# Two elementwise steps moved to GpSimd, a transposition moved, and the last sums and stores divided anew in a three-branch residual block

## The chip, the cores and the metric

The kernel runs on the 8 cores of one Trainium2 chip. Each core computes 128 of the 1024 positions of the sequence on its own and reads all the weights; no data pass between cores. The metric is the time of the slowest core in device microseconds, the median over several executions. The profile is that of one execution, on its slowest core.

## The reference, cut to what matters

```python
u = rmsnorm(x, norm_g)
(b_a, c_a, xin_a, z_a, val_b, gate_b, z_b, q_x, z_x, g_a, g_b, g_x) = split(u @ w_in)   # 12 x 1024 columns
ya = (silu(z_a) * b_a * causal_dwconv3(c_a * xin_a)) @ w_out_a
yb = (silu(z_b) * silu(layernorm(causal_dwconv31(val_b * sigmoid(gate_b)) + bias))) @ w_out_b
yx = (silu(z_x) * softmax(q k^T / 16) v) @ w_out_x          # k, v from rmsnorm(mem) @ w_kv, 4 heads
h  = x + (sigmoid(g_a)*ya + sigmoid(g_b)*yb + sigmoid(g_x)*yx) @ w_o
return rmsnorm(h, final_g)
```

Everything is float32, with 1024 model columns, 1024 positions, and 256 rows of memory.

## The kernel before, in words

Each product is made from split operands. A float32 matrix is divided into a high part in the type fp32r and a low part, the difference; a product is then high x high + low x high + high x low, three matmuls. The weights come as 72 chunks of 128 x 2048 (1 MB each) in the fixed order `CHUNK_ORDER`. For a chunk, SyncE loads it into one of the `raw` slots, ScalarE rounds it into `w_hi` (L547, four slots), VectorE subtracts and writes `raw_low`, `raw_low_after_a` or `raw_low_after_taps` (L784, `split_to`), and TensorE uses it in 8 matmuls with the high part and 4 with the low one (L1081, L1082, L1087). One tile of 512 output columns takes two chunks, (kind, n, 0) and (kind, n, 1), n being the half of the 1024 columns. The last chunks are `g_b`(1,1), `out_x`, `out_b` and `o`, the last one in the order (0,0), (1,0), (0,1), (1,1).

No scheduler is used. Each engine has its own program, executed in the order in which it is written, and semaphores join them. `split_to(c)` on VectorE means: write the low parts up to chunk c now. The steps that the change touches are, in the order of VectorE's program:

- `y_b_lo` (L801, called behind `split_to(end_of("g_b", 1))`): the low part of branch B's gated rows, from `conv_b` and `y_b_hi`, in two halves. ScalarE writes `y_b_hi` at L710. TensorE waits for both halves of `y_b_lo` before the first chunk of `out_b`.
- `join_x(n)`: L1009 multiplies the product of `out_x` (in PSUM) by the gate, in place in `sig_g_x`; L1013 adds it to `merged`, which already holds branch A's share.
- `merge_b(n)`: L1025 and L1029 do the same for branch B. After that, TensorE turns `merged` (`turn_rows`, L1162, four transpositions into the PSUM tensor `turn`), ScalarE rounds it into `merged_hi` (L723) and VectorE writes `merged_lo` (L801).
- The product with `w_o`: `part("o", 0, h)` makes columns 0 to 511, `last_tile(h)` columns 512 to 1023 in two quarters of 256. TensorE's order is `out_b`(1,0), first turn, `out_b`(1,1), `o`(0,0), second turn, `last_tile(0)`, `o`(0,1), `last_tile(1)`.
- The tail: for the three column ranges `RESID_COLS` (512, 256, 256), VectorE adds the product to the residual `x_res` (L1053) and multiplies by the gain (L1056), and ScalarE squares with a running sum (L730). Then VectorE adds the three sums (L1058), ScalarE takes the root (L733), VectorE the reciprocal (L1060), and each of the two scales one half of `out_rows` (L1063, L737). SyncE stores the halves.

GpSimd only makes the identity matrix at the start (L507, L509).

Of the kernel before, what the change touches and what calls it, by code (L numbers as in the profile page):

```python
# [15 lines left out]
P = 128  # L16
D = 1024
# [14 lines left out]
EPS = 1e-6  # L32
# [104 lines left out]
WARM_UP = 19  # L137

# [12 lines left out]
def build(nc, x_own, x_halo, mem, weights, params, norm_gains, final_g, out):  # L151
# [3 lines left out]
    with ctx:  # L155
# [95 lines left out]
        out_squares = sbuf("out_squares", [P, D], at=at)  # L251
# [19 lines left out]
        out_total = stat[:, 31:32]  # L271
# [188 lines left out]
        out_summed = sem("out_summed")  # L460
# [4 lines left out]
        out_stored = sem("out_stored")  # L465

        block = ctx.enter_context(nc.Block())

        @block.sync
        def _(sp):  # L470
            def load(c):
                slot, before, _ = RAW_PLACES[c]
                if before is not None:
                    sp.wait_ge(chunk_done, before + 1)
                elif slot == RAW_SLOTS:

                    sp.wait_ge(b_turned, 2)
                elif slot > RAW_SLOTS:

                    sp.wait_ge(ln_squares_summed, 1)  # L480
                sp.dma_start(raw_chunk(c), weights[c]).then_inc(raw_loaded[slot], 16)

            sp.dma_start(x_res[:], x_own).then_inc(own_loaded, 16)
            sp.dma_start(halo_rows[0:HALO, :], x_halo).then_inc(halo_loaded, 16)
            sp.dma_start(gains[:], norm_gains).then_inc(gain_loaded, 16)

            sp.dma_start(raw[:, 0, first_half], weights[0][:, first_half]).then_inc(first_half_loaded, 16)
            sp.dma_start(raw[:, 0, second_half], weights[0][:, second_half]).then_inc(raw_loaded[0], 16)
            for c in range(1, MEMORY_AT):
                load(c)  # L490
            for b in range(MB):
                sp.dma_start(mem_rows[:, b, :], mem[b * P:(b + 1) * P, :]).then_inc(mem_loaded[b], 16)
            load(MEMORY_AT)
            sp.dma_start(param[:], params).then_inc(param_loaded, 16)
            for c in range(MEMORY_AT + 1, CHUNKS):
                load(c)

            sp.wait_ge(pv_done, 1)
            sp.dma_start(final_gain[:], final_g.to_broadcast([P, D])).then_inc(final_loaded, 16)
            for n in (1, 0):  # L500
                sp.wait_ge(out_ready[n], 1)
                sp.dma_start(out[:, half(n)], out_rows[:, half(n)]).then_inc(out_stored, 16)
            sp.wait_ge(out_stored, 2 * 16)

        @block.gpsimd
        def _(pool):
            nc.gpsimd.memset(ident[:], 0.0).then_inc(ident_done, 1)  # L507
            pool.wait_ge(ident_done, 1)
            nc.gpsimd.affine_select(out=ident[:], in_=ident[:], compare_op=ALU.not_equal, fill=1.0, base=0,  # L509
                                    pattern=[[-1, P]], channel_multiplier=1).then_inc(ident_done, 1)  # L510

        @block.scalar
        def _(act):
# [214 lines left out]
            for i, cols in enumerate(RESID_COLS):  # L728
# [3 lines left out]
            act.wait_ge(out_summed, 1)  # L732
            act.activation(out_rootms, out_total, ACT.Sqrt, scale=1.0 / D, bias=eps[:]).then_inc(out_root, 1)  # L733

            act.wait_ge(out_gained, 1)
            act.wait_ge(out_rstd_done, 1)
            act.activation(out_rows[:, half(0)], out_rows[:, half(0)], ACT.Copy, scale=out_rstd).then_inc(out_ready[0], 1)  # L737

        @block.vector
        def _(dve):  # L740
# [260 lines left out]
            for n in range(2):  # L1001
                low_part(flat(y_b_lo, n), flat(conv_b, n), flat(y_b_hi, n), y_b_hi_done, n + 1, y_b_lo_done)
# [3 lines left out]
            def join_x(n):  # L1006
# [4 lines left out]
                dve.wait_ge(gated_x, n + 1)  # L1011
                dve.wait_ge(gated_a, n + 1)
                dve.tensor_tensor(merged[:, half(n)], merged[:, half(n)], sig_g_x[:, half(n)],  # L1013
                                  ALU.add).then_inc(joined_x, 1)
# [33 lines left out]
            for i, cols in enumerate(RESID_COLS):  # L1048
                if i == 0:
                    dve.wait_ge(chunk_done, end_of("o", 0) + 1)  # L1050
                else:
                    dve.wait_ge(last_quarters_done, i)
                dve.tensor_tensor(x_res[:, cols], last_quarter(i - 1) if i else one_bank("o", 0), x_res[:, cols],  # L1053
                                  ALU.add).then_inc(resid_done, 1)
                dve.wait_ge(resid_done, i + 1)
                dve.tensor_tensor(out_rows[:, cols], x_res[:, cols], final_gain[:, cols], ALU.mult).then_inc(out_gained, 1)  # L1056
            dve.wait_ge(out_squared, len(RESID_COLS))
            dve.tensor_reduce(out_total, out_sumsq, AX.X, ALU.add).then_inc(out_summed, 1)  # L1058
# [3 lines left out]
            dve.wait_ge(out_gained, len(RESID_COLS))  # L1062
            dve.tensor_scalar(out_rows[:, half(1)], out_rows[:, half(1)], out_rstd, None, ALU.mult).then_inc(out_ready[1], 1)  # L1063

        @block.tensor
        def _(pe):
# [98 lines left out]
            def last_tile(h):  # L1165

                c = CHUNK_AT["o", 1, h]
                for q in range(2):
                    pe.wait_ge(hi_done, SPLIT_AT[c] + 1)
# [217 lines left out]
            pe.wait_ge(merged_done, 2)  # L1387
            turn_rows(merged, 1).then_inc(merged_turned, 1)
# [58 lines left out]
```

## Time and profile before

| | |
|---|---|
| Time, median of 3 runs | 282.18 us (281.74 to 298.94) |
| The profiled execution | 282.43 us, its span on the slowest core 280.6 us |
| Spans of the eight cores | 279.6 to 280.6 us |
| Busy: TensorE | 268.1 us (96%) |
| Busy: TensorE's weight loads | 234.6 us (84%) |
| Busy: VectorE | 245.8 us (88%), 285 instructions |
| Busy: ScalarE | 222.8 us (79%) |
| Busy: GpSimd | 0.7 us (0%), 6 instructions |
| TensorE's granted clock | 0.998 of full speed, mean of core 0 |
| DMA | 78.66 MB, 280 GB/s over the span |
| Shares of the chain of waits that ended last | VectorE 37%, TensorE 25%, ScalarE 23%, issue 10%, DMA 3% |

The busy share of an engine is a mean over stages with different limits. The chain of waits is followed back from the last instruction; it goes through whatever released each step. Since the profile is one execution, and 0.25 us above the median of the runs, differences are taken against its own time of 282.43 us.

The page's line for the DMA engines, in 40 slices of 7 us each, tenths busy: the four last slices stand at 9, 0, 0 and 2.

```profile
DMA  6999999999976988899999999688999999999002
```

### The profile page before, as it was taken

How to read it: one execution, taken by the hardware profiler on the slowest of the kernel's cores; microseconds unless marked ns; L12 is line 12 of the kernel's file. 1: busy time of each engine (PE TensorE's matmuls, PEld its weight loads, DVE VectorE, ACT ScalarE, POOL GpSimd, SP SyncE). 2: the span in 40 equal slices, each digit the busy share in tenths (PEclk: the TensorE clock that was granted, in tenths of full speed). 3: DMA queues.
4: the chain of work that ended last, by engine and by line, in shares of the span. 5: the costliest groups of instructions: out<-in, count | busy, mean ns of one | idle time of the engine just before them, and what ended most of it. 6: DMA issues, size and time to landing. Idle time of an engine off the chain costs nothing.

```text
span 280.6 us, 4166 instructions; the slowest of 8 cores (279.6 to 280.6 us)
## 1 busy us (share of the span) xinstructions
PE 268.1 (96%) x1586; PEld 234.6 (84%) x1586; DVE 245.8 (88%) x285; ACT 222.8 (79%) x342; POOL 0.7 (0%) x6
## 2 busy tenths in 40 slices
PE   8989999999999999999999999998999999998991
PEld 8879999899998888899999878775788888885791
DVE  3276988898999999899899999999996987999973
ACT  4567999799999969677999496759997977865363
POOL 1000000000000000000000000000000000000000
PEclk9999999999999999999999999999999999999999
DMA  6999999999976988899999999688999999999002
GB/s 156 356 320 336 348 347 333 353 326 328 291 224 177 271 256 264 234 279 314 286 301 320 313 327 344 214 264 239 301 320 347 335 340 353 342 341 311 28 0 75
DMA packets 11728, 78.66 MB, mean 280 GB/s; under 512 B 1439, under 2 KB 1567, under 8 KB 2621
## 3 DMA queue, kind: packets, MB, share of 16 engines
q1 hardware_dynamic: 11709, 78.41, 87.0%
q8 instruction: 12, 0.20, 0.3%
q14 instruction: 7, 0.06, 0.1%
HBM read 77.88 MB, written 0.52 MB: 279 GB/s over the span
## 4 chain that ended last, share of the span: by engine, by line
DVE 37%; PE 25%; ACT 23%; issue 10%; DMA 3%; SPq 0%; DVEq 0%; ACTq 0%
DVE raw_low L784 17%; ACT tap_products L533 10%; ACT w_hi L547 7%; PE main L1117 6%; PE main L1123 5%; DVE conv_b L757 4%; PE main L1087 4%; DMA raw<-weights 3%; PE main L1081 3%; PE main L1082 3%; DVE conv_b L773 3%; DVE raw_low_after_a L784 2%; DVE conv_a L908 1%; ACT conv_b L527 1%; DVE u_parts L826 1%
## 5 line engine op out<-in xcount | busy, mean ns | idle before, releaser
L784 DVE TENSOR_TENSOR raw_low<-raw,w_hi 128x2048 fp32r<-128x2048 f32 x57 | 129.2, 2286 | 4.4 <-ACT w_hi L547 4.4
L547 ACT ACTIVATE w_hi<-raw 128x2048 fp32r<-128x2048 f32 x57 | 108.1, 1915 | 7.7 <-PE main L1087 7.6
L533 ACT ACTIVATE tap_products<-glu,param 128x128 f32<-128x128 f32 x152 | 47.4, 406 | 7.9 <-DVE conv_b L757 7.9
L1081 PE MATMUL main<-w_hi,u_parts 128*128 128x512 f32 x128 | 51.4, 401 | 0.0
L1082 PE MATMUL main<-w_hi,u_parts 128*128 128x512 f32 x128 | 50.5, 395 | 0.0
L1087 PE MATMUL main<-raw_low,u_parts 128*128 128x512 f32 x120 | 33.2, 398 | 1.5 <-DVE raw_low L784 1.5
L1134 PEld LDWEIGHTS main<-u,raw 128*128 128x128 f32 x256 | 29.2, 191 | 0.4
L1134 PE MATMUL main<-u,raw 128*128 128x130 f32 x256 | 29.3, 275 | 0.0
L1087 PEld LDWEIGHTS main<-raw_low,u_parts 128*128 128x128 f32 x120 | 22.2, 188 | 7.9 <-DVE raw_low L784 2.9
L1082 PEld LDWEIGHTS main<-w_hi,u_parts 128*128 128x128 f32 x128 | 24.1, 188 | 5.2
L1081 PEld LDWEIGHTS main<-w_hi,u_parts 128*128 128x128 f32 x128 | 24.1, 188 | 5.1
L773 DVE SCALAR_TENSOR_TENSOR conv_b<-glu,param,conv_b 128x128 f32<-128x128 f32 x88 | 25.4, 346 | 1.8
L757 DVE TENSOR_TENSOR conv_b<-conv_b,tap_products 128x1024 f32<-128x1024 f32 x19 | 23.2, 1222 | 1.8 <-ACT tap_products L533 1.0
L1117 PE MATMUL main<-u_parts,w_hi 128*128 128x316 f32 x128 | 20.5, 311 | 1.2 <-DVE u_parts L826 1.1
L1117 PEld LDWEIGHTS main<-u_parts,w_hi 128*128 128x128 f32 x128 | 18.6, 188 | 1.6 <-DVE u_parts L826 1.1
L1123 PE MATMUL main<-u_parts,raw_low 128*128 128x158 f32 x128 | 15.4, 273 | 0.6 <-DVE raw_low L801 0.6
L1123 PEld LDWEIGHTS main<-u_parts,raw_low 128*128 128x128 f32 x128 | 15.1, 191 | 0.8 <-DVE raw_low L801 0.8
L1148 PE MATMUL main<-mem_hi,w_hi 128*128 128x256 f32 x64 | 15.4, 281 | 0.0
L1149 PE MATMUL main<-mem_lo,w_hi 128*128 128x256 f32 x64 | 15.4, 281 | 0.0
L1081 PE MATMUL main<-w_hi,mem_hi 128*128 128x512 f32 x32 | 12.6, 395 | 0.0
L1082 PE MATMUL main<-w_hi,mem_lo 128*128 128x512 f32 x32 | 12.6, 395 | 0.0
L1149 PEld LDWEIGHTS main<-mem_lo,w_hi 128*128 128x128 f32 x64 | 12.1, 189 | 0.1
(204 smaller groups left out, 389.2 us busy)
## 6 DMA issues: line engine op xcount, KB each, us to landing
raw<-weights SPq DMA_DIRECT2D x65, 1024.0 KB, 9.3
raw_after_a<-weights SPq DMA_DIRECT2D x3, 1024.0 KB, 14.7
raw_after_taps<-weights SPq DMA_DIRECT2D x3, 1024.0 KB, 16.2
raw<-weights SPq DMA_DIRECT2D x2, 512.0 KB, 8.7
mem_rows<-mem SPq DMA_DIRECT2D x2, 512.0 KB, 22.4
x_res<-x_own SPq DMA_DIRECT2D x1, 512.0 KB, 3.6
final_gain<-final_g SPq DMA_DIRECT2D x1, 512.0 KB, 17.1
out<-out_rows SPq DMA_DIRECT2D x2, 256.0 KB, 2.4
```

Of the source, the lines that this page charges most:

```text
L533: act.activation(tap_products[:, tap % 2, c, :], window, ACT.Copy, scale=weight).then_inc(tap_multiplied, 1)
L547: act.activation(w_hi[:, m % SPLIT_SLOTS, :], raw_chunk(n), ACT.Copy).then_inc(hi_done, 1)
L757: dve.tensor_tensor(conv_b[:], conv_b[:], tap_products[:, tap % 2, :, :], ALU.add).then_inc(tap_added, 1)
L773: dve.scalar_tensor_tensor(out=conv_b[:, c, :], in0=glu[:, c, tap:tap + TOK], scalar=param[:, at:at + 1], in1=conv_b[:, c, :], op0=ALU.mul ...
L784: dve.tensor_tensor(w_lo(n), raw_chunk(n), w_hi[:, m % SPLIT_SLOTS, :].bitcast(F32), ALU.subtract).then_inc(lo_done, 1)
L1081: pe.matmul(into, rows_hi[:, at, rows], hi, start=at == 0, stop=False)
L1082: pe.matmul(into, rows_lo[:, at, rows], hi, start=False, stop=False)
L1087: last = pe.matmul(into, rows_hi[:, at, rows], lo, start=False, stop=at == KB - 1)
L1117: pe.matmul(into, w_hi[:, slot, cols], u_parts[:, at, :], start=at == 0, stop=False)
L1123: last = pe.matmul(into, w_lo(c)[:, cols], u_hi[:, at, :], start=False, stop=at == KB - 1)
L1134: last = pe.matmul(into[:, b, :], raw_chunk(c)[:, cols], u[:, at, :], start=at == 0 and b == 0, stop=at == KB - 1 and b == PAIR - 1)
L1149: pe.matmul(into, hi, mem_lo[:, at, :], start=False, stop=False)
```

## The change

1. GpSimd makes both halves of `y_b_lo`, with the same subtraction.
2. GpSimd makes the joining adds of branch x (`merged` + `sig_g_x`), one for each half. VectorE keeps the products.
3. TensorE does the second turn of `merged` between the two quarters of `last_tile(0)`, not ahead of it.
4. VectorE makes the squares and their sum of the last 256 columns in one instruction that starts from 1024 x EPS. It also adds the first two sums and divides them by 1024 ahead of time, and that goes into the root as its bias.
5. VectorE scales and SyncE stores columns 384 to 1023; ScalarE scales columns 0 to 383 and stores them from its own queue.

```diff
+ACT_COLS = 384
@@ sync
-            for n in (1, 0):
-                sp.wait_ge(out_ready[n], 1)
-                sp.dma_start(out[:, half(n)], out_rows[:, half(n)]).then_inc(out_stored, 16)
-            sp.wait_ge(out_stored, 2 * 16)
+            sp.wait_ge(out_ready[1], 1)
+            sp.dma_start(out[:, ACT_COLS:D], out_rows[:, ACT_COLS:D]).then_inc(out_stored, 16)
+            sp.wait_ge(out_stored, 16)
@@ gpsimd
+            for n in range(2):
+                pool.wait_ge(y_b_hi_done, n + 1)
+                pool.tensor_tensor(flat(y_b_lo, n), flat(conv_b, n), flat(y_b_hi, n).bitcast(F32),
+                                   ALU.subtract).then_inc(y_b_lo_done, 1)
+            for n in range(2):
+                pool.wait_ge(gated_x, n + 1)
+                pool.wait_ge(gated_a, n + 1)
+                pool.tensor_tensor(merged[:, half(n)], merged[:, half(n)], sig_g_x[:, half(n)],
+                                   ALU.add).then_inc(joined_x, 1)
@@ scalar
-            for i, cols in enumerate(RESID_COLS):
+            for i, cols in enumerate(RESID_COLS[:2]):
...
-            act.wait_ge(out_summed, 1)
-            act.activation(out_rootms, out_total, ACT.Sqrt, scale=1.0 / D, bias=eps[:]).then_inc(out_root, 1)
-
+            act.wait_ge(out_base_done, 1)
+            act.wait_ge(last_squared, 1)
+            act.activation(out_rootms, out_sumsq[:, 2:3], ACT.Sqrt, scale=1.0 / D, bias=out_base).then_inc(out_root, 1)
             act.wait_ge(out_gained, 1)
             act.wait_ge(out_rstd_done, 1)
-            act.activation(out_rows[:, half(0)], out_rows[:, half(0)], ACT.Copy, scale=out_rstd).then_inc(out_ready[0], 1)
+            act.activation(out_rows[:, 0:ACT_COLS], out_rows[:, 0:ACT_COLS], ACT.Copy, scale=out_rstd).then_inc(out_ready[0], 1)
+            act.wait_ge(out_ready[0], 1)
+            act.dma_start(out[:, 0:ACT_COLS], out_rows[:, 0:ACT_COLS]).then_inc(left_stored, 16)
+            act.wait_ge(left_stored, 16)
@@ vector
-            for n in range(2):
-                low_part(flat(y_b_lo, n), flat(conv_b, n), flat(y_b_hi, n), y_b_hi_done, n + 1, y_b_lo_done)
...
-                dve.wait_ge(gated_x, n + 1)
-                dve.wait_ge(gated_a, n + 1)
-                dve.tensor_tensor(merged[:, half(n)], merged[:, half(n)], sig_g_x[:, half(n)],
-                                  ALU.add).then_inc(joined_x, 1)
...
+            resid(0, chunk_done, end_of("o", 0) + 1, one_bank("o", 0))
+            gained(0)
+            resid(1, last_quarters_done, 1, last_quarter(0))
+            gained(1)
+            dve.wait_ge(out_squared, 2)
+            dve.tensor_scalar(out_base, out_sumsq[:, 0:1], out_sumsq[:, 1:2], 1.0 / D, op0=ALU.add,
+                              op1=ALU.mult).then_inc(out_base_done, 1)
+            resid(2, last_quarters_done, 2, last_quarter(1))
+            dve.tensor_tensor_reduce(last_squares[:], x_res[:, RESID_COLS[2]], x_res[:, RESID_COLS[2]], 1.0, D * EPS, ALU.mult,
+                                     ALU.add, out_sumsq[:, 2:3]).then_inc(last_squared, 1)
+            gained(2)
             dve.wait_ge(out_root, 1)
             dve.reciprocal(out_rstd, out_rootms).then_inc(out_rstd_done, 1)
             dve.wait_ge(out_rstd_done, 1)
-            dve.wait_ge(out_gained, len(RESID_COLS))
-            dve.tensor_scalar(out_rows[:, half(1)], out_rows[:, half(1)], out_rstd, None, ALU.mult).then_inc(out_ready[1], 1)
+            dve.wait_ge(out_gained, 3)
+            dve.tensor_scalar(out_rows[:, ACT_COLS:D], out_rows[:, ACT_COLS:D], out_rstd, None,
+                              ALU.mult).then_inc(out_ready[1], 1)
@@ tensor, last_tile(h)
                 for q in range(2):
+                    if h == 0 and q == 1:
+                        pe.wait_ge(merged_done, 2)
+                        turn_rows(merged, 1).then_inc(merged_turned, 1)
...
             part("o", 0, 0, merged_hi, merged_lo, slice(0, TOK))
-            pe.wait_ge(merged_done, 2)
-            turn_rows(merged, 1).then_inc(merged_turned, 1)
             last_tile(0)
```

In the changed program the lines stand some 13 to 24 further down: `split_to`'s subtraction is L800 there, `low_part`'s L817.

VectorE's program from the low part of `g_b`(1,1) to the end of `merge_b(0)`, before:

```order
L784 TENSOR_TENSOR raw_low<-raw,w_hi 128x2048 [waits hi_done]
L801 TENSOR_TENSOR y_b_lo<-conv_b,y_b_hi 128x512 [waits y_b_hi_done] x2
L784 TENSOR_TENSOR raw_low_after_taps<-raw_after_taps,w_hi 128x2048 [waits hi_done]
L784 TENSOR_TENSOR raw_low<-raw,w_hi 128x2048 [waits hi_done] x3
L1009 TENSOR_TENSOR sig_g_x<-main,sig_g_x 128x512 [waits g_x_done,chunk_done]
L1013 TENSOR_TENSOR merged<-merged,sig_g_x 128x512 [waits gated_a,gated_x]
L784 TENSOR_TENSOR raw_low<-raw,w_hi 128x2048 [waits hi_done]
L1009 TENSOR_TENSOR sig_g_x<-main,sig_g_x 128x512 [waits g_x_done,chunk_done]
L1013 TENSOR_TENSOR merged<-merged,sig_g_x 128x512 [waits gated_a,gated_x]
L784 TENSOR_TENSOR raw_low<-raw,w_hi 128x2048 [waits hi_done] x2
L1025 TENSOR_TENSOR sig_g_b<-main,sig_g_b 128x512 [waits g_b_done,chunk_done]
L1029 TENSOR_TENSOR merged<-merged,sig_g_b 128x512 [waits joined_x,gated_b]
```

and in the changed program:

```order
L800 TENSOR_TENSOR raw_low<-raw,w_hi 128x2048 [waits hi_done]
L800 TENSOR_TENSOR raw_low_after_taps<-raw_after_taps,w_hi 128x2048 [waits hi_done]
L800 TENSOR_TENSOR raw_low<-raw,w_hi 128x2048 [waits hi_done] x3
L1023 TENSOR_TENSOR sig_g_x<-main,sig_g_x 128x512 [waits g_x_done,chunk_done]
L800 TENSOR_TENSOR raw_low<-raw,w_hi 128x2048 [waits hi_done]
L1023 TENSOR_TENSOR sig_g_x<-main,sig_g_x 128x512 [waits g_x_done,chunk_done]
L800 TENSOR_TENSOR raw_low<-raw,w_hi 128x2048 [waits hi_done] x2
L1035 TENSOR_TENSOR sig_g_b<-main,sig_g_b 128x512 [waits g_b_done,chunk_done]
L1039 TENSOR_TENSOR merged<-merged,sig_g_b 128x512 [waits joined_x,gated_b]
```

The two `y_b_lo` and the two adds into `merged` from `sig_g_x` are gone from the queue; what is left keeps its order, and `merge_b(0)` waits for `joined_x` from another engine.

TensorE's program around `last_tile(0)` (the matmuls of 128x256 from `raw_low_after_a`), before: the end of `o`(0,0), the turn, the first quarter, and, behind the dots, the end of the second quarter and the start of `o`(0,1):

```order
L1087 MATMUL main<-raw_low,merged_hi 128x512 x3
L1162 MATMUL turn<-ident,merged 128x128 [waits merged_done]
L1162 MATMUL turn<-ident,merged 128x128 x3
L1173 MATMUL main<-w_hi,merged_hi 128x256 [waits hi_done]
L1174 MATMUL main<-w_hi,merged_lo 128x256
...
L1179 MATMUL main<-raw_low_after_a,merged_hi 128x256 [waits lo_done]
L1179 MATMUL main<-raw_low_after_a,merged_hi 128x256 x3
L1081 MATMUL main<-w_hi,merged_hi 128x512 [waits hi_done,merged_lo_done]
```

and in the changed program, from the end of the first quarter:

```order
L1203 MATMUL main<-raw_low_after_a,merged_hi 128x256 [waits lo_done]
L1203 MATMUL main<-raw_low_after_a,merged_hi 128x256 x3
L1183 MATMUL turn<-ident,merged 128x128 [waits merged_done]
L1183 MATMUL turn<-ident,merged 128x128 x3
L1197 MATMUL main<-w_hi,merged_hi 128x256 [waits hi_done]
L1198 MATMUL main<-w_hi,merged_lo 128x256
...
L1203 MATMUL main<-raw_low_after_a,merged_hi 128x256 [waits lo_done]
L1203 MATMUL main<-raw_low_after_a,merged_hi 128x256 x3
L1102 MATMUL main<-w_hi,merged_hi 128x512 [waits hi_done,merged_lo_done]
```

The wait for `merged_done` and the four transpositions now stand behind the first quarter, one quarter ahead of `o`(0,1), which waits for `merged_lo_done`.

VectorE's tail, before, from the last addition of the residual:

```order
L1053 TENSOR_TENSOR x_res<-main,x_res 128x256 [waits last_quarters_done]
L1056 TENSOR_TENSOR out_rows<-x_res,final_gain 128x256 [waits resid_done]
L1058 TENSOR_REDUCE stat<-stat 128x1 [waits out_squared]
L1060 RECIPROCAL stat<-stat 128x1 [waits out_root]
L1063 TENSOR_SCALAR out_rows<-out_rows,stat 128x512 [waits out_gained,out_rstd_done]
```

and in the changed program, from the early combination of two sums:

```order
L1073 TENSOR_SCALAR stat<-stat 128x1 [waits out_squared]
L1061 TENSOR_TENSOR x_res<-main,x_res 128x256 [waits last_quarters_done]
L1076 ISA last_squares,stat<-x_res 128x256 [waits resid_done]
L1076 ISA stat 128x1
L1066 TENSOR_TENSOR out_rows<-x_res,final_gain 128x256
L1080 RECIPROCAL stat<-stat 128x1 [waits out_root]
L1083 TENSOR_SCALAR out_rows<-out_rows,stat 128x640 [waits out_gained,out_rstd_done]
```

A small instruction that waits for ScalarE's squares now stands ahead of the last `x_res`, and the last squares with the read of their sum stand between `x_res` and the gain product.

## Rows read from the trace of the kernel before

**Rows 1.** Waits of TensorE, 195 us to the end: total us, times, longest us.
```profile
PE turn L1162 <- DVE merged L1029: 1.4, 1, 1.4
```

**Rows 2.** TensorE's timeline: start us, us, engine, line, op, out<-in, count.
```profile
257.03 1.09 PE L1087 MATMUL main<-raw_low,y_b_hi 128*128 128x512 f32 x4
...
259.52 0.66 PE L1162 MATMUL turn<-ident,merged 128*128 128x128 f32 x4 [1.40 <-DVE merged L1029]
...
265.85 0.66 PE L1162 MATMUL turn<-ident,merged 128*128 128x128 f32 x4
...
269.20 0.40 PE L1081 MATMUL main<-w_hi,merged_hi 128*128 128x512 f32 x1
...
272.94 0.64 PE L1179 MATMUL main<-raw_low_after_taps,merged_hi 128*128 128x256 f32 x4
```

**Rows 3.** VectorE's timeline, 233 us to the last part of the projection.
```profile
233.17 1.29 DVE L801 TENSOR_TENSOR y_x_lo<-turn,y_x_hi 128x512 fp32r<-128x512 f32 x2 [2.59 <-ACT y_x_hi L714]
...
238.78 1.28 DVE L801 TENSOR_TENSOR y_b_lo<-conv_b,y_b_hi 128x512 fp32r<-128x512 f32 x2
...
242.19 6.69 DVE L784 TENSOR_TENSOR raw_low<-raw,w_hi 128x2048 fp32r<-128x2048 f32 x3
...
248.79 0.68 DVE L1009 TENSOR_TENSOR sig_g_x<-main,sig_g_x 128x512 f32<-128x512 f32 x1
249.51 0.69 DVE L1013 TENSOR_TENSOR merged<-merged,sig_g_x 128x512 f32<-128x512 f32 x1
...
253.65 4.49 DVE L784 TENSOR_TENSOR raw_low<-raw,w_hi 128x2048 fp32r<-128x2048 f32 x2
258.05 0.68 DVE L1025 TENSOR_TENSOR sig_g_b<-main,sig_g_b 128x512 f32<-128x512 f32 x1
258.77 0.69 DVE L1029 TENSOR_TENSOR merged<-merged,sig_g_b 128x512 f32<-128x512 f32 x1
...
265.10 0.69 DVE L1029 TENSOR_TENSOR merged<-merged,sig_g_b 128x512 f32<-128x512 f32 x1
```

**Rows 4.** Timelines of ScalarE from 227 us, and of GpSimd (last row).
```profile
227.04 1.15 ACT L710 ACTIVATE y_b_hi<-conv_b 128x512 fp32r<-128x512 f32 x2
...
232.54 1.09 ACT L714 ACTIVATE y_x_hi<-turn 128x512 fp32r<-128x512 f32 x2 [0.74 <-PE turn L1162]
...
266.54 0.60 ACT L723 ACTIVATE merged_hi<-turn 128x512 fp32r<-128x512 f32 x1 [3.93 <-PE turn L1162]
267.04 1.91 ACT L547 ACTIVATE w_hi<-raw_after_taps 128x2048 fp32r<-128x2048 f32 x1
...
1.17 0.29 POOL L509 TENSOR_SCALAR_AFFINE_SELECT ident<-ident 128x128 f32<-128x128 f32 x1 [0.22 <-POOL ident L507]
```

**Rows 5.** Timeline of the tail, from the last product's end.
```profile
275.03 0.42 DVE L1053 TENSOR_TENSOR x_res<-main,x_res 128x256 f32<-128x256 f32 x1 [0.53 <-PE main L1179]
275.49 0.42 ACT L730 ACTIVATE out_squares<-x_res 128x256 f32<-128x256 f32 x1 [0.90 <-DVE x_res L1053]
...
276.22 0.29 ACT L733 ACTIVATE stat<-stat,eps 128x1 f32<-128x1 f32 x1 [0.22 <-DVE stat L1058]
276.55 0.16 DVE L1060 RECIPROCAL stat<-stat 128x1 f32<-128x1 f32 x1 [0.36 <-ACT stat L733]
276.75 0.49 DVE L1063 TENSOR_SCALAR out_rows<-out_rows,stat 128x512 f32<-128x512 f32 x1
276.80 0.72 ACT L737 ACTIVATE out_rows<-out_rows,stat 128x512 f32<-128x512 f32 x1 [0.29 <-DVE stat L1060]
```

**Rows 6.** The fused square and sum at L808: duration ns min/median/max, first and last start.
```profile
L808 DVE CUSTOM_DVE_ANT_0 halo_squares<-halo_rows x1: 1211/1211/1211, 5.0 to 5.0; 30x1024 f32<-30x1024 f32 x1
L808 DVE DVE_READ_ACCUMULATOR2_ANT stat<- x1: 70/70/70, 6.2 to 6.2; 30x1 f32 x1
```

**Rows 7.** The stores of the result, by the tensor `out`: duration ns, starts, landing.
```profile
L502 SPq DMA_DIRECT2D out<-out_rows x2: 348/390/433, 277.3 to 277.7; - x2
...
DMA to landing us min/median/max: 2.2/2.4/2.6
```

More of the change, by code:

```diff
@@ L250, in build @@
         prob_lo = sbuf("prob_lo", [P, MB, HEADS, TOK], F32R, at=at + block_bytes)
-        out_squares = sbuf("out_squares", [P, D], at=at)
+        out_squares = sbuf("out_squares", [P, COLS + QUARTER], at=at)
+        last_squares = sbuf("last_squares", [P, QUARTER], at=at + (COLS + QUARTER) * 4)
         final_gain = sbuf("final_gain", [P, D], at=at + block_bytes)
@@ L270, in build @@
         out_sumsq = stat[:, 28:31]
-        out_total = stat[:, 31:32]
+        out_base = stat[:, 31:32]
         out_rootms = stat[:, 32:33]
@@ L459, in build @@
         out_squared = sem("out_squared")
-        out_summed = sem("out_summed")
+        out_base_done = sem("out_base_done")
+        last_squared = sem("last_squared")
         out_root = sem("out_root")
@@ L465, in build @@
         out_stored = sem("out_stored")
+        left_stored = sem("left_stored")
         block = ctx.enter_context(nc.Block())
@@ L1046, in _, with resid, gained @@
             dve.wait_ge(final_loaded, 16)
[L1048 to L1054, printed above, removed]
+            def resid(i, ready, count, product):
+                cols = RESID_COLS[i]
+                dve.wait_ge(ready, count)
+                dve.tensor_tensor(x_res[:, cols], product, x_res[:, cols], ALU.add).then_inc(resid_done, 1)
                 dve.wait_ge(resid_done, i + 1)
+            def gained(i):
+                cols = RESID_COLS[i]
                 dve.tensor_tensor(out_rows[:, cols], x_res[:, cols], final_gain[:, cols], ALU.mult).then_inc(out_gained, 1)
-            dve.wait_ge(out_squared, len(RESID_COLS))
-            dve.tensor_reduce(out_total, out_sumsq, AX.X, ALU.add).then_inc(out_summed, 1)
+            resid(0, chunk_done, end_of("o", 0) + 1, one_bank("o", 0))
[9 more added lines that the diff above has]
+            gained(2)
             dve.wait_ge(out_root, 1)
```

## The prediction

> **What bounds the kernel now.** I read the waits of TensorE first. From 195 us to the end only one of them is above 0.7 us: the turn of the first half of `merged` waits 1.4 us for VectorE's add at L1029 [rows 1]. Everywhere else in that stretch TensorE has work, so a change on another engine is worth only what it takes out of such a wait, or out of the tail behind the last matmul. TensorE's rows give the place: the last group of `out_b`(1,0) starts at 257.03 and takes 0.93 us until a successor could start, 257.96; the turn starts at 259.52. That is a hole of 1.56 us. A second hole, before the turn at 265.85, is small: `merged` is ready at 265.10 + 0.69 = 265.79, and the matmuls before are done some 0.24 us before the turn [rows 2, 3].
>
> VectorE's rows say why the first hole is there [rows 3]. It works without a pause from 238.78 to the add at 258.77. Its order is its program's order: two `y_b_lo` halves at 238.78 (0.61 us apart, 1.21 in all), four `raw_low` of 2.20 each (three of them in the row at 242.19), then a product and an add for branch x (248.79, 249.51), `raw_low`, product and add again, two `raw_low` (253.65), and only then the two instructions of `merge_b(0)`. Their inputs, the chunks of `out_b`(0), are there one chunk of TensorE before 257.96; a chunk is 12 matmuls and 2.8 us (three times the 0.93 of its last four), so 255.2. So the hole is VectorE's backlog, and each microsecond taken off VectorE ahead of 258.05 closes one, up to 1.56.
>
> The tail is a chain of short steps over three engines, and then two stores that SyncE issues one after the other, at 277.3 and 277.7; the later lands 2.6 us on, about 280.3 of the 280.6 us span [rows 5, 7].
>
> **The change part by part.**
>
> 1. *`y_b_lo` to GpSimd.* 1.21 us leave VectorE. They are ready to be made from 227.04 + 1.15 us on, and TensorE wants them three chunks before 257.96, at 249.6, where `out_b`(0,0) begins: 21 us of cover for two instructions. Were they to get in the way of `raw_low` around 228 to 232, VectorE's idle 2.59 us before 233.17 absorbs it [rows 3, 4]. If that cover went, TensorE would wait at `out_b`(0,0). Cost nothing, and the gain is the 1.21 us.
>
> 2. *The joining adds to GpSimd.* VectorE issues the next instruction 0.61 us after a half-width one, and waited 0.11 between product and add (248.79 to 249.51 against 0.61): 0.72 us off for each of two adds, so 2.65 us in all with part 1, if GpSimd and VectorE work side by side. `merge_b(0)` would then begin at 258.05 - 2.65 = 255.4, its add would end at 256.8, and the turn would find TensorE still busy until 257.96: the full 1.56 us.
>    GpSimd's price for an add of 128x512 stands in no row. From below it is VectorE's own 0.69. From above, GpSimd's only two-dimensional instruction with an input takes 0.29 for 128 columns, 1.16 for 512, and with the second operand read after the first 2.3 [rows 3, 4]. I take 1.2, nearest the row scaled by columns alone.
>    Nor does a row show GpSimd beside a two-operand VectorE instruction: GpSimd is through at 1.5 us [rows 4]. The cost to VectorE lies between 0 (side by side) and the full length of each add (taking turns). I take turns, since the nearest rows, the adds as they stand now, are in series with `raw_low`, and since both engines would then read two operands each from SBUF; neither excludes the other value. Worked through with 1.2: `raw_low` for `out_b`(0,1) starts at 248.19 and ends at 250.4; the first add then runs to 251.7 beside the second product (it reads PSUM), `raw_low` for `out_b`(1,0) begins 0.65 late, at 251.7; the second add takes 253.9 to 255.1 between two `raw_low`; `merge_b(0)` begins at 257.27, 0.78 earlier than now. The turn starts at 258.74. **Gain 0.8 us**, 0.8 short of the full hole. The second half of `joined_x` is first needed by `o`(0,0), at about 262, and holds up nothing.
>    No row here shows how the two engines share. The Trainium skill (SBUF — State Buffer, "Who interferes with whom") says that VectorE with two SBUF inputs and a GpSimd instruction that reads SBUF exclude each other for a whole instruction, and the one that comes second stands still; by it the sum is the one for taking turns, without it that for side by side. The Trainium skill (GPSIMD Engine Reference, "Elementwise — side-by-side cycle accounting") gives 4497 ns for 2048 columns of a two-input add; a quarter is 1.1 us, an estimate; by it the two turns cost 0.2 less, and the sum would be 1.6.
>
> 3. *The second turn moved* behind the first quarter of `last_tile(0)`. Unmoved it would still wait the 0.24, since VectorE reaches `merge_b(1)` as much earlier as TensorE does; moved, it waits for nothing: 0.24 gained. But all behind the turn comes 1.4 us later relative to TensorE: `merged_hi` follows the turn's start by 0.69 (265.85 to 266.54), `merged_lo` 0.63 after that, as `y_x_lo` now follows `y_x_hi` (232.54 to 233.17), and takes 0.69, so `o`(0,1) can start 2.0 us after the turn, and TensorE, with the turn and one quarter between (the 3.35 from 265.85 to 269.20 less a quarter of 1.4), arrives after 1.9: a new wait of 0.1 to 0.15. Net **0.1 us**. Queued behind `merged_hi` on ScalarE is the last rounding (267.04): with its 1.91 it would run from 267.43 to 269.34, `raw_low_after_taps` from there for 2.28 to 271.6, where TensorE asks for it at 272.05 (3.74 after `o`(0,1) starts, 269.20 to 272.94). That leaves 0.4 us; gone, it would cost what it lacks [rows 2 to 4].
>
> 4. *Last squares on VectorE.* Count from the last `x_res` (275.03). Now: square at 0.46, root at 1.19, reciprocal at 1.52, ScalarE's scaling at 1.77. Then: the fused square and sum starts at 0.46; 1024 columns took 1.21, and 768 fewer at 0.27 a 256 (0.69 against 0.42) make 0.40, with the read of the sum 0.07: 0.93. Root at 0.96 to 1.25, reciprocal at 1.29. The gain product for the last quarter (0.42) lies under the root. Gain 0.23, and ScalarE's scaling starts at 1.54. The early combination of two sums stands in VectorE's queue before the last `x_res`; it waits for ScalarE's second square, has 1.4 us between the last two quarters for a `x_res`, a gain product and that square, none over 0.5 us, and costs nothing [rows 5, 6].
>
> 5. *Split 384/640, two queues.* VectorE's scaling of 512 takes 0.49; 640 lie between 0.49 and 0.61, I take 0.56: from 1.49 to 2.05, stored from 2.07. ScalarE's 384 start at 1.54 and take between 0.54 and 0.72, I take 0.61: 2.15, stored from 2.2 by its own queue. The later lands at 2.2 + 2.6 = 4.8, against 277.7 - 275.03 + 2.6 = 5.3 now. With part 4, **0.5 us** (from 0, if ScalarE's queue, never used so far, is slower to its first store, to 0.9 with the shorter landing of 2.2) [rows 5, 7].
>
> **Sum**: 0.8 + 0.1 + 0.5 = 1.4 us. The profiled execution took 282.43, so 281.0 on its scale. It stood 0.25 above the median of the runs, 282.18, so the median should come to 280.8.
>
> **The rivals.**
> - *Side by side*: neither engine holds the other. The first turn gains 1.56: 1.56 + 0.1 + 0.5 = 2.2, so 280.0. For it: no row shows the two in each other's way. Against: no row shows them together at all.
> - *GpSimd too dear* (the other side, slower than before): in turns, each microsecond of its price p delays `merge_b(0)` by two. At 1.2 the turn comes 0.8 early; the 0.6 of the other terms is eaten as well from p = 1.9 on. At p = 3, twice and more the scaled row, the turn comes 2.8 late and the median is 282.2 + 2.8 - 0.6 = 284.4. The place to see it is the add `merged<-merged,sig_g_b` held up behind GpSimd. The upper bound of 2.3 gives 283.0, so it is not excluded; over 2% (5.6 us) would need p near 4.7.
> - *The tail gives nothing*: the first store from ScalarE's queue starts cold and lands 0.5 to 1 us later. Then the gain is 0.4 to 0.9: 281.3 to 281.8. For it: no row has a store from there. Against: SyncE's two stores landed within 2.2 and 2.6 us, and ScalarE has nothing else to do at that point [rows 7].
>
> **How the numbers follow.** Taking turns 0.5 (own range 280.4 to 281.2), side by side 0.28, a tail without gain 0.14, GpSimd too dear 0.08. The median is 280.8. From 279.6 (side by side with the shorter landing) to 281.9 (the tail's rival, or p = 1.75) lie over 8 in 10. About 2% is what a measurement of this kernel tells from no change, and no case but a GpSimd price near 4.7 or an unseen one crosses it: within 2% 0.97, faster 0.01, slower 0.02.
>
> **What would show it.** In the new profile TensorE's wait for L1029's add should be near 0.8; near 0 means side by side, above 1.4 a dear GpSimd. GpSimd's two adds should each lie between `raw_low` instructions, with gaps of about 0.65 and 1.2 in VectorE's row that were not there; were these gaps absent, part 2's serial term is wrong. The second turn should wait for nothing, and `o`(0,1) about 0.15. `last_squares` should take 0.4, the root start 0.96 after the last `x_res`, and the two stores be issued within 0.2 us. Wrong it would be above all if a wait appears before 228 us, where nothing was touched, or if `raw_low_after_taps` ends later than TensorE asks.

## The result, and the profile after

The changed kernel takes 281.0 us (median of 6 runs, 280.69 to 299.7), the kernel before 282.49 in the runs beside it. The ratio is 0.9947, with a 95% interval from 0.9927 to 0.9967: faster by 1.5 us, somewhere between 0.9 and 2.1, and within the 2% that the forecast put at 0.97. The profiled execution took 280.69 us, with a span of 278.9. Some executions of either kernel lose 15 us and more on one die, and the comparison leaves them out.

TensorE's waits after, from 195 us to the end (total us, times, longest):

```profile
PE main L1108 <- DVE raw_low_after_a L800: 0.7, 1, 0.7
PE turn L1183 <- DVE merged L1039: 0.4, 1, 0.4
PE main L1108 <- DVE raw_low L800: 0.2, 1, 0.2
```

The turn waits 0.4 us where it waited 1.4 [rows 1]. GpSimd's two pairs of instructions, and VectorE beside the second pair (timelines: start us, us, engine, line, op, out<-in, count):

```profile
227.46 5.22 POOL L517 TENSOR_TENSOR y_b_lo<-conv_b,y_b_hi 128x512 fp32r<-128x512 f32 x2 [225.99 <-ACT y_b_hi L723]
248.06 6.59 POOL L522 TENSOR_TENSOR merged<-merged,sig_g_x 128x512 f32<-128x512 f32 x2 [15.38 <-DVE sig_g_x L1023]
```

```profile
247.30 0.68 DVE L1023 TENSOR_TENSOR sig_g_x<-main,sig_g_x 128x512 f32<-128x512 f32 x1
247.90 2.28 DVE L800 TENSOR_TENSOR raw_low<-raw,w_hi 128x2048 fp32r<-128x2048 f32 x1
250.10 0.68 DVE L1023 TENSOR_TENSOR sig_g_x<-main,sig_g_x 128x512 f32<-128x512 f32 x1
250.70 6.10 DVE L800 TENSOR_TENSOR raw_low<-raw,w_hi 128x2048 fp32r<-128x2048 f32 x2
256.72 0.68 DVE L1035 TENSOR_TENSOR sig_g_b<-main,sig_g_b 128x512 f32<-128x512 f32 x1
257.44 0.69 DVE L1039 TENSOR_TENSOR merged<-merged,sig_g_b 128x512 f32<-128x512 f32 x1
```

The two `raw_low` ahead of `merge_b(0)` take 6.10 us together where they took 4.49 at 253.65 [rows 3]. The 1.6 us more are in the record's own length, not in a wait that a semaphore would show: the view of waits does not list them. The two joining adds fill 6.59 us together; a half of `y_b_lo`, as large as one of them, takes GpSimd 1.29 us with nothing in its way.

TensorE's timeline at the places of [rows 2]:

```profile
256.74 1.09 PE L1108 MATMUL main<-raw_low,y_b_hi 128*128 128x512 f32 x4
258.18 0.66 PE L1183 MATMUL turn<-ident,merged 128*128 128x128 f32 x4 [0.35 <-DVE merged L1039]
...
265.70 0.60 PE L1183 MATMUL turn<-ident,merged 128*128 128x128 f32 x4
...
267.09 0.63 PE L1203 MATMUL main<-raw_low_after_a,merged_hi 128*128 128x256 f32 x4
267.71 0.50 PE L1102 MATMUL main<-w_hi,merged_hi 128*128 128x512 f32 x1
```

The first hole is 258.18 - (256.74 + 0.93) = 0.51 us, from 1.56. The second turn waits for nothing; `o`(0,1) could start at 267.57 and starts at 267.71, a new hole of 0.14. The tail, from the last `x_res`:

```profile
273.64 0.42 DVE L1061 TENSOR_TENSOR x_res<-main,x_res 128x256 f32<-128x256 f32 x1
274.10 0.42 DVE L1076 CUSTOM_DVE_ANT_0 last_squares<-x_res 128x256 f32<-128x256 f32 x1
...
274.96 0.16 DVE L1080 RECIPROCAL stat<-stat 128x1 f32<-128x1 f32 x1
275.15 0.55 DVE L1083 TENSOR_SCALAR out_rows<-out_rows,stat 128x640 f32<-128x640 f32 x1
```

```profile
274.63 0.29 ACT L747 ACTIVATE stat<-stat 128x1 f32<-128x1 f32 x1 [1.36 <-DVE stat L1076]
275.21 0.61 ACT L750 ACTIVATE out_rows<-out_rows,stat 128x384 f32<-128x384 f32 x1 [0.29 <-DVE stat L1080]
275.86 0.37 ACTq L752 DMA_DIRECT2D out<-out_rows  x1
```

**One stretch as the measure.** An effect of 0.1 to 1 us drowns in the time of a run, because the start of `y_x_lo` alone, before which the change touches nothing on TensorE's path, lies between 232.0 and 233.2 us on the eight cores before. From there on, the cores agree. Start of `y_x_lo` to start of the last `x_res` is 275.03 - 233.17 = 41.86 us in [rows 3, 5] and 273.64 - 232.88 = 40.76 after. Read in the same way on each core of each profile (median of 8 cores; in all but one kernel no core is off by over 0.03):

| kernel | `y_x_lo` to last `x_res`, us | last `x_res` to the end, us | ratio to before, 95% interval |
|---|---|---|---|
| before | 41.85 | 5.48 | |
| changed | 40.75 | 5.31 | 0.9947 (0.9927 to 0.9967) |
| adds_back | 40.60 | 5.36 | 0.9945 (0.9927 to 0.9962) |
| low_back | 41.95 | 5.30 | 0.9991 (0.9969 to 1.0014) |
| turn_back | 40.78 | 5.27 | 0.9965 (0.9939 to 0.9992) |
| late_add | 40.20 | 5.31 | 0.9937 (0.9919 to 0.9955) |
| adds_double | 41.84 | 5.34 | 1.0001 (0.9975 to 1.0027) |
| stores_sync | 40.76 | 5.41 | 0.9967 (0.9943 to 0.9990) |
| fill_read | 46.71 (46.50 to 47.82) | 5.30 | one run, no ratio |
| fill_write | 40.77 | 5.32 | one run, no ratio |
| after_again | 40.76 | 5.44 | 0.9959 (0.9929 to 0.9989) |
| late_add_again | 40.20 | 5.32 | 0.9959 (0.9929 to 0.9990) |
| adds_split | 40.20 | 5.43 | 0.9944 (0.9924 to 0.9965) |
| warm_gpsimd | 40.66 | 5.29 | one run, no ratio |

So the change takes 1.10 us out of the stretch. What it takes out of the tail is less sure: 0.17 by these two profiles, but all the other kernels except `stores_sync` have the changed tail too, and theirs last 5.27 to 5.44 us, which makes 0.04 to 0.21. On the two cores shown the spans differ by 1.7 us: 0.29 ahead of `y_x_lo` (233.17 against 232.88), 1.10 in the stretch and 0.31 in the tail.

### The profile page after: what moved, and what is told of

Its sections match the earlier page's. It is cut to its first block, busy times and chain, and to the rows that moved or that the text cites. A ratio compares the mean times of both kernels' runs of the same rounds, so it can differ in the third digit from the quotient of the medians.

```text
span 278.9 us, 4168 instructions; the slowest of 8 cores (278.3 to 278.9 us)
## 1 busy us (share of the span) xinstructions
PE 269.0 (96%) x1586; PEld 235.7 (85%) x1586; DVE 245.3 (88%) x283; ACT 222.2 (80%) x340; POOL 12.5 (4%) x10
## 4 chain that ended last, share of the span: by engine, by line
DVE 36%; PE 28%; ACT 19%; issue 12%; DMA 3%; SPq 0%; DVEq 0%; ACTq 0%
DVE raw_low L800 16%; ACT tap_products L546 8%; ACT w_hi L560 6%; PE main L1138 6%; DVE conv_b L773 5%; PE main L1144 5%; PE main L1108 4%; PE main L1102 3%; PE main L1103 3%; DVE conv_b L789 3%; DMA raw<-weights 3%; DVE raw_low_after_a L800 2%; DVE conv_a L924 1%; ACT conv_b L540 1%; PE turn L1183 1%
## 5 line engine op out<-in xcount | busy, mean ns | idle before, releaser
L800 DVE TENSOR_TENSOR raw_low<-raw,w_hi 128x2048 fp32r<-128x2048 f32 x57 | 130.7, 2311 | 4.4 <-ACT w_hi L560 4.4
L1138 PE MATMUL main<-u_parts,w_hi 128*128 128x316 f32 x128 | 21.8, 326 | 0.6 <-DVE u_parts L842 0.5
L1138 PEld LDWEIGHTS main<-u_parts,w_hi 128*128 128x128 f32 x128 | 20.0, 201 | 1.0 <-issue 0.8
L517 POOL TENSOR_TENSOR y_b_lo<-conv_b,y_b_hi 128x512 fp32r<-128x512 f32 x2 | 5.2, 2630 | 226.0 <-ACT y_b_hi L723 226.0
```

The source lines that it names most:

```text
L800: dve.tensor_tensor(w_lo(n), raw_chunk(n), w_hi[:, m % SPLIT_SLOTS, :].bitcast(F32), ALU.subtract).then_inc(lo_done, 1)
L1138: pe.matmul(into, w_hi[:, slot, cols], u_parts[:, at, :], start=at == 0, stop=False)
```

## The experiments

**Each part undone.** `adds_back` takes the two adds from GpSimd's program and puts them behind their products on VectorE:

```diff
@@ gpsimd
-            for n in range(2):
-                pool.wait_ge(gated_x, n + 1)
-                pool.wait_ge(gated_a, n + 1)
-                pool.tensor_tensor(merged[:, half(n)], merged[:, half(n)], sig_g_x[:, half(n)],
-                                   ALU.add).then_inc(joined_x, 1)
@@ vector, join_x
+                dve.wait_ge(gated_x, n + 1)
+                dve.wait_ge(gated_a, n + 1)
+                dve.tensor_tensor(merged[:, half(n)], merged[:, half(n)], sig_g_x[:, half(n)],
+                                  ALU.add).then_inc(joined_x, 1)
```

> The changed kernel with its two joining adds back on VectorE, behind their products. Taking turns: the adds cost VectorE 1.4 us again (two of 0.72) and give back the 1.6 us for which its two raw_low stood behind GpSimd (6.10 us for the two, 4.49 before), so merge_b(0) begins within 0.2 us of where it does now, TensorE's wait for its add stays at 0.4 or below, and the time is that of the changed kernel within 0.2 us. Rival, the adds do earn their place on GpSimd: the turn waits 1 us more, and the time grows by 0.7 to 1.0 us.

The stretch is 0.15 us shorter than in the changed kernel: the two `raw_low` are back at 4.49 us, and the first turn waits less (core 0, timeline and waits):

```profile
251.76 4.49 DVE L795 TENSOR_TENSOR raw_low<-raw,w_hi 128x2048 fp32r<-128x2048 f32 x2
```

```profile
PE turn L1182 <- DVE merged L1038: 0.2, 1, 0.2
```

The adds on GpSimd earn nothing; they cost 0.15 us in the stretch. The times, with ratios of 0.9945 and 0.9947, cannot tell the two kernels apart. `low_back` instead returns `y_b_lo` to VectorE behind `split_to(end_of("g_b", 1))`, as in the kernel before, and leaves the adds on GpSimd.

> The changed kernel with y_b_lo back on VectorE, the adds still on GpSimd. If y_b_lo carries the gain at the first turn: merge_b(0) begins 1.2 us later, TensorE's wait for its add grows from 0.4 to 1.6 us, and the time by 1.1 to 1.2 us, to no more than 0.4 us below the kernel before. Rival, the gain comes from the adds and the tail: the time grows by less than 0.5 us.

TensorE's wait for the first turn, on core 0:

```profile
PE turn L1181 <- DVE merged L1037: 1.5, 1, 1.5
```

The stretch is 41.95 us, 1.20 longer than in the changed kernel and even 0.10 longer than before. The 1.21 us of `y_b_lo` are the gain; its rival fell.

`turn_back` puts the second turn ahead of `last_tile(0)` again, where the `-` lines of the change had it.

> The changed kernel with the second turn ahead of last_tile(0) again. If the move is worth 0.1 us: the turn waits 0.2 us for merged, o(0,1) no longer waits its 0.14 us, and the time changes by 0.1 us, too little to be told. Rival, the move is worth more than its two waits say: TensorE waits over 0.4 us at the turn and the time grows by 0.3 us or more.

40.78 against 40.75: the move is worth 0.03 us in the changed kernel, by the stretch, which is no more than cores of one kernel differ by. The ratio, 0.9965, says nothing against it, its interval holds the changed kernel's value.

**Do the engines take turns, and over what?** `fill_read` and `fill_write` put extra work on GpSimd where VectorE has `raw_low` back to back; the results are unused. Behind GpSimd's `y_b_lo`:

```diff
+            pool.wait_ge(lo_done, SPLIT_AT[CHUNK_AT["out_x", 0, 0]] + 1)
+            for i in range(4):        # fill_write: range(6), and memset(out_rows[:], 0.0) as the instruction
+                if i:
+                    pool.wait_ge(filled, i)
+                pool.tensor_tensor(out_rows[:, half(0)], flat(y_b_hi, 0).bitcast(F32),
+                                   flat(y_b_hi, 1).bitcast(F32), ALU.add).then_inc(filled, 1)
```

> The changed kernel with four more additions of 128x512 on GpSimd (their result is not used), released when VectorE has made the low part of out_x(0,0), where VectorE has five raw_low back to back. Taking turns: each needs 1.25 us alone, and VectorE's row of raw_low shows up to 1.2 us more for each that gets in, in all 4 to 5 us; where one does not get in it shows as long as one or more raw_low, and the rest pushes the joining adds back. merge_b(0) begins 4 to 5 us later and the time grows by about as much. Side by side: raw_low keeps 2.20 us, each addition takes 1.25, and nothing is later.

> The same with six memsets of 128x1024 in place of the four additions: GpSimd writes and reads nothing. If the engines hold each other only where both read SBUF: raw_low keeps 2.20 us and the memsets their own price, and nothing is later than in the changed kernel. If any GpSimd instruction on SBUF holds VectorE: raw_low is longer by about the length of each memset, as with the additions.

Timelines of `fill_read` (core 0), VectorE and GpSimd:

```profile
235.76 2.29 DVE L806 TENSOR_TENSOR raw_low<-raw,w_hi 128x2048 fp32r<-128x2048 f32 x1
237.96 3.40 DVE L806 TENSOR_TENSOR raw_low_after_taps<-raw_after_taps,w_hi 128x2048 fp32r<-128x2048 f32 x1
241.28 9.98 DVE L806 TENSOR_TENSOR raw_low<-raw,w_hi 128x2048 fp32r<-128x2048 f32 x3
```

```profile
235.92 13.19 POOL L524 TENSOR_TENSOR out_rows<-y_b_hi 128x512 f32<-128x512 f32 x4 [3.77 <-DVE raw_low_after_a L806]
```

and of `fill_write`:

```profile
237.69 2.29 DVE L806 TENSOR_TENSOR raw_low_after_taps<-raw_after_taps,w_hi 128x2048 fp32r<-128x2048 f32 x1
239.89 6.69 DVE L806 TENSOR_TENSOR raw_low<-raw,w_hi 128x2048 fp32r<-128x2048 f32 x3
```

```profile
235.63 6.03 POOL L524 MEMSET out_rows<- 128x1024 f32 x6 [3.75 <-DVE raw_low_after_a L806]
```

With additions the four `raw_low` take 13.4 us where four take 9.0: 1.1 us more for each of the four additions, and an addition fills 3.3 us, one `raw_low` of 2.2 and its own 1.1. They alternate, one for one. These stalls are 4.4 us; the stretch grows by 5.96, where 4 to 5 were expected, and where the rest arises is not shown. With memsets of 0.96 us nothing is longer and the stretch stays at 40.77. So here the two engines held each other when both instructions read two operands in SBUF, and not when GpSimd only wrote. VectorE's products for branch x, with one operand in PSUM, keep their 0.68 us beside a GpSimd add (250.10 in the changed kernel). The Trainium skill (SBUF — State Buffer, "Who interferes with whom") states the rule more widely, for a VectorE instruction with two inputs in SBUF beside any GpSimd instruction that reads SBUF, and excepts those that only write. The trace agrees in the two cases tried: a `raw_low` takes 3.4 us beside the additions and 2.28 beside the memsets. `fill_write`'s one time, 284.14 us, is not its own: its core 5 had lost 4 us before `y_x_lo` (236.35), and its stretch there is 40.78.

**The price doubled.** `adds_double` runs each joining add twice on GpSimd, first into an unused tensor:

```diff
+                pool.tensor_tensor(out_rows[:, half(n)], merged[:, half(n)], sig_g_x[:, half(n)], ALU.add)
                 pool.tensor_tensor(merged[:, half(n)], merged[:, half(n)], sig_g_x[:, half(n)],
```

> The changed kernel with each joining add preceded by one more addition of the same size on GpSimd, its result unused: the price p of a joined half goes from 1.25 to 2.5. By the prediction's rule of two microseconds a microsecond: merge_b(0) begins up to 2.5 us later, TensorE's wait at the first turn goes from 0.4 to 2.4 to 2.9 us, the time to 283.4. Side by side: joined_x would be late by 2.5 us at most but VectorE not, and the first half's add would still be there before merge_b(0): no change.

Core 0, GpSimd, VectorE and TensorE's waits from 232 us:

```profile
250.75 3.34 POOL L523 TENSOR_TENSOR merged<-merged,sig_g_x 128x512 f32<-128x512 f32 x1
254.06 3.34 POOL L522 TENSOR_TENSOR out_rows<-merged,sig_g_x 128x512 f32<-128x512 f32 x1
257.36 1.72 POOL L523 TENSOR_TENSOR merged<-merged,sig_g_x 128x512 f32<-128x512 f32 x1
```

```profile
250.15 6.10 DVE L801 TENSOR_TENSOR raw_low<-raw,w_hi 128x2048 fp32r<-128x2048 f32 x2
256.17 0.68 DVE L1036 TENSOR_TENSOR sig_g_b<-main,sig_g_b 128x512 f32<-128x512 f32 x1
256.88 1.06 DVE L1040 TENSOR_TENSOR merged<-merged,sig_g_b 128x512 f32<-128x512 f32 x1
257.87 3.36 DVE L801 TENSOR_TENSOR raw_low<-raw,w_hi 128x2048 fp32r<-128x2048 f32 x1
```

```profile
PE turn L1184 <- DVE merged L1040: 0.7, 1, 0.7
PE main L1103 <- DVE merged_lo L818: 0.4, 1, 0.4
```

Neither theory's number came: the stretch grows by 1.09 us, not by 2.4 and not by 0. Ahead of `merge_b(0)` nothing changes at all (6.10 us again), because only one GpSimd instruction gets in between two of VectorE's. The doubled work comes later, into `merge_b(0)`'s add (1.06 for 0.69) and the next `raw_low` (3.36 for 2.28), and through `merged_lo` to TensorE. Counted from `y_x_lo` on core 0, the first turn starts 0.38 us later than in the changed kernel, and `o`(0,0) 0.97 us later.

**Is a first use late?** The first half of `y_b_lo` took 3.97 us, the second 1.29. It started at 227.46, 0.6 us before one `raw_low` ended, yet stood behind the next too. `warm_gpsimd` makes a small addition at the start:

```diff
+            pool.wait_ge(ident_done, 2)
+            pool.tensor_tensor(warmed[:], ident[:, 0:8], ident[:, 0:8], ALU.add).then_inc(filled, 1)
+            pool.wait_ge(filled, 1)
```

> The changed kernel with one small addition of 128x8 on GpSimd at the start, so that y_b_lo is no longer its first TENSOR_TENSOR. The first half of y_b_lo took 3.97 us where the second took 1.29: it stood behind two raw_low, though one ended 0.6 us after its start. If a first use of the instruction makes it late: the first half now takes about 1.8 us, it gets in between the two raw_low, and the second raw_low is longer by 1.1 us. If it only asked too late for its turn: 3.97 us again, and raw_low unchanged.

By tile `y_b_lo`, core 0 (duration ns min/median/max, first and last start):

```profile
L522 POOL TENSOR_TENSOR y_b_lo<-conv_b,y_b_hi x2: 1277/2596/3916, 227.1 to 231.0; 128x512 fp32r<-128x512 f32 x2
```

3.92 us again: it is not the first use. An addition that started 2.0 us before a `raw_low` ended got in ahead of the next one (`fill_read`, 235.92), and `y_b_lo`, 0.6 us before, did not. But lateness alone does not decide. In `adds_double` the last add started 0.6 us before the add of `merge_b(0)` ended (257.36 against 256.88 + 1.06) and still got in ahead of the next `raw_low`, which is why that one took 3.36 us; it is so on all eight cores. That add followed another on GpSimd without a pause, while `y_b_lo` came after some 225 us of waiting. Whether this is the difference is not shown, and the cause stays open. The stretch of this run is 0.1 us shorter than the changed kernel's; I cannot say why.

**The second queue.** `stores_sync` gives ScalarE's store back to SyncE, behind the one of 640 columns.

> The changed kernel with both stores issued by SyncE, the 640 columns first, then the 384. If the second queue is worth what the tail showed: the second store is issued 0.3 us later than ScalarE's now, and the time grows by 0.2 to 0.4 us. Rival, ScalarE's queue gives nothing (a first store from it lands later, 2.6 us): the time stays within 0.1 us.

The second store is issued 2.48 us after the last `x_res` instead of 2.22, as expected, but the end moves by only 0.10. By the tensor `out`, changed kernel on core 1, and `stores_sync` on core 0:

```profile
L505 SPq DMA_DIRECT2D out<-out_rows x1: 348/348/348, 275.4 to 275.4; - x1
L752 ACTq DMA_DIRECT2D out<-out_rows x1: 368/368/368, 275.5 to 275.5; - x1
...
DMA to landing us min/median/max: 2.4/2.6/2.7
```

```profile
L507 SPq DMA_DIRECT2D out<-out_rows x1: 432/432/432, 275.1 to 275.1; - x1
...
DMA to landing us min/median/max: 2.2/2.5/2.8
```

The longer of the two landings, over the eight cores, is 2.4 to 2.8 us before, with a median of 2.46, 2.6 to 3.0 in the changed kernel (median 2.69), and 2.4 to 2.8 in `stores_sync` (median 2.48). So a second store that ScalarE issues 0.1 us behind the first takes 0.2 us longer to land than one that SyncE issues 0.4 us behind. The run changes the queue and the spacing at once, and does not say which of them does it. One number holds in all three kernels: the last landing comes 2.8 us after the *first* store is issued (medians 2.85, 2.81 and 2.82), whenever the second follows. The 0.10 of the table is no effect either, since the tail of `after_again`, the changed kernel once more, is 5.44. The second queue earns nothing that these profiles show.

**A better place for the second add.** Its sum is needed only by `merge_b(1)`. `late_add` lets it wait until `merge_b(0)` is through, and TensorE's `o`(0,0) waits for the products:

```diff
@@ gpsimd
+                if n == 1:
+                    pool.wait_ge(merged_done, 1)
@@ tensor
-            pe.wait_ge(joined_x, 2)
+            pe.wait_ge(gated_x, 2)
```

> The changed kernel, with GpSimd's second add made to wait until merge_b(0) is done, and o(0,0) on TensorE waiting for the product of branch x (which frees the bank) and not for the add. Taking turns: VectorE's second stall (1.0 us) goes from ahead of merge_b(0) to raw_low_after_a behind it, merge_b(0) begins 1.0 us earlier, the first turn does not wait (0.4 us now), merge_b(1) comes 0.6 us later than now against the schedule and is covered by the second turn's place one quarter further on; the time falls by 0.3 to 0.4 us. Rival, the stall is only moved: a wait of 0.3 us or more shows at the second turn or at o(0,1), and the time stays.

On core 0, VectorE:

```profile
251.49 4.99 DVE L802 TENSOR_TENSOR raw_low<-raw,w_hi 128x2048 fp32r<-128x2048 f32 x2
...
260.53 2.80 DVE L802 TENSOR_TENSOR raw_low_after_a<-raw_after_a,w_hi 128x2048 fp32r<-128x2048 f32 x1
```

The stretch falls to 40.20 us, 0.55 below the changed kernel, where 0.3 to 0.4 were expected; VectorE's two `raw_low` ahead of `merge_b(0)` take 4.99 us, the next stall (2.80 for 2.28) falls on `raw_low_after_a`, and TensorE's view of waits has no row from 232 us on. `adds_split` reaches the same without GpSimd's adds: the first behind its product on VectorE, the second moved to just ahead of `merge_b(1)`.

```diff
@@ vector, on adds_back with the same change on TensorE
             join_x(0)
+            add_x(0)
...
             split_to(end_of("out_b", 1) + 2)
+            add_x(1)
             merge_b(1)
```

> The changed kernel again, as the measure for the two beside it on one chip. From the start of y_x_lo to the last x_res 40.75 us on all cores, as in its first profile; time 0.4 to 0.7% below the kernel before.

> The kernel with GpSimd's second add behind merge_b(0), again. Its stretch from y_x_lo to the last x_res was 40.20 us against 40.75; if that is all, its time lies 0.5 us (0.2%) below the changed kernel's on the same chip, and 0.6 to 0.8% below the kernel before. Rival: the stretch is shorter and the time is not, since the difference is within what two executions differ by ahead of it.

> Only y_b_lo on GpSimd; both joining adds on VectorE, the first behind its product, the second moved down to just ahead of merge_b(1). VectorE then has 0.72 us in place of a stall of 0.6 ahead of merge_b(0), whose add should come 23.6 to 23.7 us after y_x_lo (23.45 with the late add on GpSimd), early enough that the first turn does not wait. If the adds earn nothing on GpSimd: the stretch is 40.2 us, as with the late add. Rival, VectorE is too late somewhere behind: 40.4 us or more, with a wait of TensorE at the second turn, o(0,1) or raw_low_after_taps.

Stretches of 40.76, 40.20 and 40.20 us, as expected. Their times on one chip are 281.84, 281.63 and 281.49, with ratios of 0.9959, 0.9959 and 0.9944 whose intervals overlap: half a microsecond is shown by the stretch and not by the time. `adds_split` is at least as good as either kernel, and simpler; it is faster than the kernel before by its interval. Against `adds_back` (40.60 us), it differs only in where VectorE makes the second add, and in that TensorE no longer waits for it: together these are worth 0.40 us.

## Why the prediction was right, and where its steps missed

The forecast was 280.8 us in a range from 279.6 to 281.9; measured 281.0. The mechanism held: VectorE's backlog ahead of `merge_b(0)` was the hole, and turns are taken. Point by point:

- *`y_b_lo`, 1.21 us off VectorE, cost hidden*: right, 1.20 by `low_back`. The cover worked as named: GpSimd was through by 232.7, in VectorE's idle time before `y_x_lo`, and VectorE's two `raw_low` beside it took 4.48 us as before.
- *The adds, in turns*: right in kind, a little off in size. GpSimd's price was 1.29 us for 1.2 taken. The two stalls cost VectorE 1.6 us for 1.85, since a GpSimd addition holds it 1.1 us and not its whole 1.29. The first turn's hole closed by 1.05 us, not 0.8, and the gaps that the prediction looked for in VectorE's row did not come: the stalls are inside the records of `raw_low`. What it did not draw from its own numbers is that the adds then earn less than nothing: 1.44 off VectorE, 1.85 back on, and as measured 1.46 and 1.6. `adds_back` shows 0.15 us.
- *The rule of two microseconds a microsecond*, on which the slower rival's price rested, is wrong where the price comes in more instructions: `adds_double` gives 1.09 us for 1.25 us more a half, since one GpSimd instruction gets in between two of VectorE's. For one longer instruction it was not tried.
- *The second turn, net 0.1*: 0.03 by `turn_back`. The new hole of 0.14 came as worked out; what the sum lacks is that the eight matmuls with the high part behind it then take 1.97 us, where they take 1.86 in `turn_back` (core 0). `raw_low_after_taps` ended at 271.06 where TensorE asked at 271.56: 0.5 us to spare, 0.4 forecast.
- *The tail, 0.5 us*: mis-sized; it gave 0.17, or 0.04 to 0.21 with the other profiles of this tail. Each compute step came within 0.03 us (root at 0.99 for 0.96, scaling 0.55 for 0.56, stores at 2.10 and 2.22 for 2.07 and 2.2). The term that failed is the stores': the sum let the end follow the second store, by 2.6 us. Measured, it comes 2.8 us after the first store, which was issued only 0.14 us earlier than before. Of the forecast's two ends, 5.3 before and 4.8 after, the eight cores have 5.08 and 4.90 (medians from the last `x_res` to the last landing): the 2.6 us was the long landing of core 0, where the median core has 2.46.
- *Side by side* is excluded by the 6.10 us; *a tail without gain* was the nearest rival, a third of the term or less being left.

The misses of 0.25 too little at the turn and 0.33 too much in the tail nearly cancel, and the sum of 1.4 stands beside 1.27 in stretch and tail. That the total came so close is in part luck. The 2% named as what a measurement tells was too coarse: the interval is 0.2% to either side, and 0.5% stands clear of it.

## What to carry to other kernels

Where GpSimd gets an elementwise step with two SBUF operands, count it nearly in full on VectorE too wherever VectorE has such instructions (here 1.1 us of 1.29), and give it only work that falls into VectorE's idle time or long before its use; a step that VectorE does in 0.7 us did as well here, and more simply, moved down in VectorE's own queue to just ahead of its reader (40.20 us in `adds_split` and in `late_add`). A stall of this kind is seen in the length of a record, not in the waits. And effects below 1 us are best read from a stretch between two instructions that stand in every variant, on all cores.

## What the runs showed of the hardware that I had not expected

- Two-operand instructions of VectorE and GpSimd alternate one for one (raw_low stalls of 1.1 us, slots of 3.3 us, four times in a row). Yet the first half of `y_b_lo`, which starts 0.5 us before VectorE's next one, is passed over once, and the last add of `adds_double`, which starts as late, is not.
- The stretch of 40 us is the same on eight cores and in separate executions to 0.03 us (40.75 to 40.78 in the changed kernel, `after_again` and `stores_sync`), while the 230 us ahead of it differ by over 1 us.
- The last of two stores lands 2.8 us after the first is issued, whether the second follows by 0.4 us on the same queue or by 0.1 us on another (medians 2.81 to 2.85 us over eight cores). Whether the queue or the spacing makes the second one's own landing 0.2 us longer is open.
- The supply of weights has little to spare here. In the kernel before and in the changed one, ScalarE's last roundings wait for TensorE to free a slot, 0.88 us each. In all other runs but `stores_sync`, `fill_read` and `fill_write` they wait for the weights instead on one core or more, for over 1 us at least once, and the stretch of those cores is no longer for it. In `warm_gpsimd` (core 0, timeline; in brackets the idle time before):

```profile
255.40 1.92 ACT L565 ACTIVATE w_hi<-raw_after_a 128x2048 fp32r<-128x2048 f32 x1 [1.32 <-DMA raw_after_a<-weights]
```
